# Layer 1 of a two-layer decoder trunk: another order of the projection tiles and V transposes inside a round, and a narrower wait ahead of the scores

**Profiler page.** One profiled execution on the slowest core, in us unless ns is written; L12 is line 12 of the kernel. 1 busy time (PEld: TensorE's weight loads), 2 busy tenths in 40 slices (PEclk: granted clock), 3 DMA queues, 4 the chain that ended last, 5 costly groups with the idle time before them and its releaser, 6 DMA issues.

```text
span 1573.7 us, 23704 instructions; the slowest of 8 cores (1558.4 to 1573.7 us)
## 1 busy us (share of the span) xinstructions
PE 1257.0 (80%) x7584; PEld 584.5 (37%) x7584; DVE 611.8 (39%) x1128; ACT 791.7 (50%) x1324; POOL 230.2 (15%) x212
## 2 busy tenths in 40 slices
PE   0355799888343489999998989989899899898679
PEld 0132355533111234333443444434444444344344
DVE  1030154520344410134454544544545445454733
ACT  3050111144233464455776767767767777676510
POOL 2020100003423222000111110111101111011410
PEclk9655899999576789999999999999999999999579
DMA  9919667643301125021112221121321211202613
GB/s 215 190 16 145 81 141 161 159 97 74 80 40 54 54 68 80 1 41 21 21 22 41 32 31 21 21 31 22 43 29 21 31 21 21 31 1 71 251 62 153
DMA packets 100199, 106.06 MB, mean 67 GB/s; under 512 B 44016, under 2 KB 80112, under 8 KB 100080
## 3 DMA queue, kind: packets, MB, share of 16 engines
q0 software_dynamic: 52368, 44.67, 20.2%
q1 hardware_dynamic: 47712, 59.88, 11.7%
HBM read 124.03 MB, written 25.17 MB: 95 GB/s over the span
## 4 chain that ended last, share of the span: by engine, by line
PE 68%; DMA 10%; ACT 10%; issue 6%; DVE 4%; POOL 2%; ACTq 0%; DVEq 0%; POOLq 0%; SPq 0%
PE bank L1080 30%; DMA arena<-ada_w 7%; PE bank L1120 6%; PE bank L581 5%; PE bank L1150 5%; PE bank L1355 4%; PE bank L799 4%; PE bank L760 3%; PE bank L1090 3%; PE bank L610 3%; DMA arena<-w 2%; ACT arena L1177 1%; PE bank L1107 1%; ACT arena L1197 1%; ACT arena L429 1%
## 5 line engine op out<-in xcount | busy, mean ns | idle before, releaser
L1080 PE MATMUL bank<-hT,arena 128*128 128x512 bf16 x2304 | 574.4, 380 | 0.0
L1080 PEld LDWEIGHTS bank<-hT,arena 128*128 128x128 bf16 x2304 | 207.2, 98 | 230.8 <-issue 28.0
L1197 ACT ACTIVATE arena<-bank 128x512 bf16<-128x512 f32 (+1 forms) x320 | 177.1, 563 | 28.9 <-PE bank L1120 28.7
L1186 ACT ACTIVATE arena<-bank,epsb 128x512 f32<-128x512 f32 x192 | 132.3, 689 | 102.7 <-PE bank L1090 101.1
L1177 ACT ACTIVATE arena<-bank 128x512 bf16<-128x512 f32 x192 | 113.1, 589 | 91.9 <-PE bank L1080 91.9
L1120 PE MATMUL bank<-arena 64*128 64x256 bf16 (+1 forms) x768 | 122.9, 264 | 31.6 <-DVE arena L1257 19.2
L1257 DVE SCALAR_TENSOR_TENSOR arena<-bank,vecs_s,arena 128x512 bf16<-128x512 f32 x96 | 72.1, 751 | 172.4 <-ACT arena L1189 172.4
L1257 DVE SCALAR_TENSOR_TENSOR arena<-bank,gq,arena 128x512 bf16<-128x512 f32 x96 | 72.1, 751 | 171.1 <-ACT arena L1189 171.1
L1305 POOL TENSOR_TENSOR arena<-arena 64x512 f32<-64x512 f32 x64 | 74.4, 1162 | 435.4 <-ACT arena L1208 435.2
L1271 DVE TENSOR_TENSOR arena<-arena 128x512 bf16<-128x512 bf16 x240 | 109.3, 458 | 69.3 <-ACT arena L1197 67.8
L1189 ACT ACTIVATE arena<-arena 128x512 f32<-128x512 f32 x192 | 121.3, 632 | 18.1 <-ACT arena L1186 0.4
(11 more groups left out here) (93 smaller groups left out, 1251.2 us busy)
## 6 DMA issues: line engine op xcount, KB each, us to landing
arena<-w POOLq DMA_DIRECT2D x24, 768.0 KB, 7.2
arena<-ada_w POOLq DMA_DIRECT2D x6, 2048.0 KB, 31.7
arena<-x SPq DMA_DIRECT2D x16, 512.0 KB, 25.8
arena<-wo SPq DMA_DIRECT2D x16, 512.0 KB, 5.3
x_spill<-arena SPq DMA_DIRECT2D x16, 512.0 KB, 2.6
arena<-w POOLq DMA_DIRECT2D x8, 512.0 KB, 8.8
u_bounce<-arena SPq DMA_DIRECT2D x8, 512.0 KB, 3.2
arena<-u_bounce SPq DMA_DIRECT2D x8, 512.0 KB, 5.0
```

Of the source, the lines that this page charges most:

```text
L1080: r = e.matmul(o, lhsT=gsl[g][:, dc, c0:c0 + 128], rhs=h, start=(dc == 0), stop=(dc == 7))
L1186: e.activation(out=sdt[n % 3][:, :], in_=banks[3][:, :], func=AF.Ln, scale=1.0 / 64, bias=epsb[:, 0:1]).then_inc(s_ln, 1)
L1197: e.activation(out=PT[slot][:, 0:tot], in_=banks[4 + RING_SC[p] % 2][:, 0:tot], func=AF.Exp).then_inc(s_exp, 1)
```

**Timings so far.**

| | before |
|---|---|
| median of three runs (lowest, highest) | 1574.47 us (1573.15, 1576.02) |
| the profiled execution | 1575.21 us, span 1573.7 us |
| spans of the eight cores | 1558.4 to 1573.7 us |
| PE busy | 1257.0 us (80%) |
| ACT busy | 791.7 us (50%) |
| DVE busy | 611.8 us (39%) |
| chain that ended last | PE 68%, DMA 10%, ACT 10%, issue 6%, DVE 4% |
| squares on ACT (L1177), mean of one | 589 ns |
| PE idle before the scores (L1120), released by the scaled q or k (L1257), whole span | 19.2 us in 8 waits |

**Reference program.**

```python
proj = h @ w_in                                    # (2048, 1024) @ (1024, 3*3*1024 + 1024)
for g, (window, dilation) in enumerate(DILATED_GROUPS):
    q = rms_norm(qkv[:, :, g, 0], q_norm[g])       # per head of 64
    k = rms_norm(qkv[:, :, g, 1], k_norm[g])
    v = qkv[:, :, g, 2]
    o, lse = dilated_window_group(q, k, v, window, dilation, slopes)
o = sum over g of softmax(lse)[g] * o[g]
return (o * silu(z)) @ w_out
```

**Patch.** Inside each group's 12 slots the order of the tiles becomes v0 q0 v1 q1 v2 q2 v3 q3 k0 k1 k2 k3; before it was v0 q0 q1 v1 q2 q3 v2 k0 v3 k1 k2 k3. The four packs of V transposes of a group, which stood in slots 9 (one), 10 (two) and 11 (one), stand one each in slots 8 to 11. The first score pack of a round, which waited until all 24 q and k tiles of its round were scaled, now waits for the eight of group 0; the first packs of group 1 and of group 2 wait for theirs. The work itself is the same.

```diff
 UNITS = []
 for _g in range(3):
-    UNITS += [("v", _g, 0, 0), ("qk", _g, 0, 0), ("qk", _g, 0, 1), ("v", _g, 0, 1), ("qk", _g, 0, 2), ("qk", _g, 0, 3),
-              ("v", _g, 0, 2), ("qk", _g, 1, 0), ("v", _g, 0, 3), ("qk", _g, 1, 1), ("qk", _g, 1, 2), ("qk", _g, 1, 3)]
+    for _t in range(4):
+        UNITS += [("v", _g, 0, _t), ("qk", _g, 0, _t)]
+    UNITS += [("qk", _g, 1, _t) for _t in range(4)]
...
-VT_AT = {12 * _g + p: [4 * _g + b for b in bs] for _g in range(3) for p, bs in ((9, (0,)), (10, (1, 2)), (11, (3,)))}
+VT_AT = {12 * _g + 8 + _b: [4 * _g + _b] for _g in range(3) for _b in range(4)}
...
-        if p % (2 * NPK) == 0:
-            e.wait_ge(s_qk, 24 * (hp + 1))
+        if p % (2 * NPK) in (0, NP0, NP0 + 2):
+
+            e.wait_ge(s_qk, 24 * hp + 8 * (g + 1))
```

**Estimate beforehand.** The prediction took PE to bound the rounds of layer 1. Stalls removed, 17 + 26 = 43 us, less 8 us back in slot 8 and 7 us of waits for squares, gave -28 us: 1546 us, range 1528 to 1562.

**Outcome.** The kernel now needs 2.7% less time.

The changed kernel takes 1531.99 us (median; 1531.02 to 1532.68) against 1575.24 us for the kernel before on the same chip: a ratio of 0.9726, 95% interval [0.971, 0.9743], 43.3 us less. Faster, as forecast, by more than the 28 us that the sum gave. In experiments 1 and 6 one execution of four was in a slow state, at a lower granted clock on one die, and the times given there are medians of the other three.

What follows compares the result with a forecast made beforehand.

Steps and rivals of the forecast that it cites:

- the 28 us that the sum gave: Whole kernel: -43 + 8 + 7 = -28 us, so 1546 us; faster was given 0.91.
- the wait at the start of a round: First score pack of a round: the narrower wait removes the stall, 17 us counted of 19.2.
- the second pack of transposes in a slot: V transposes in layer 1: one pack a slot removes the double ones, gaining 26 us.
- a new wait of 9.3 us: Slot 8, transposes behind two score packs: about 1.1 us once a round, 8 us back.
- the cut: Round-start term: 19.2 us with the last round, counted as 17 since the drain goes on to wait for ACT.
- ACT in the runs of five q and k tiles: Sum of squares on PE: ACT has no room left, adding 7 us of waits for squares to 8.5.
- ACT falling 2.5 us behind in each run of five: Rival, q and k runs: PE waits 2.5 us in 21 runs, 52 us, ending near 1591 us; slower given 0.05.

Runs made afterwards that it cites:

- experiments 1: The changed kernel with the wide wait put back: a round's first score pack waits for all 24 q and k tiles; 1555.1 us.
- 6: The changed kernel with the old tile order and single transpose packs in slots 9 to 12 of groups 0 and 1, 8 to 11 of group 2; 1522.2 us.

**Why the prediction was right, and where its sum fell short.**

The kernel became faster because two waits of TensorE (PE), the engine that sets the time in layer 1, went away, and little of them came back in another place: the wait at the start of a round, worth 21.3 us, and the second pack of transposes in a slot, worth 30.6 us, against a new wait of 9.3 us. Layer 1 on one core, from its first projection to its first output matmul, took 868.5 us before and 826.8 after. The prediction had this mechanism, and the direction followed from it; its sum of 28 us was short of the 43.3 us measured because every one of its terms was off in size, the last one most.

- **The wait at the start of a round**, where the first score pack waited for the last k tile of the round before. The prediction gave it 17 us: the recorded 19.2 us, cut because the drain, from the last projection to the output projection, waits for ScalarE (ACT) anyway. Narrowing that wait alone, on the kernel before, took 21.3 us off layer 1; widening it again in the changed kernel put 23.1 us on it and made the whole 1555.1 us instead of 1532.0. Counted by slots, the narrowing gained 15.6 us in the first slots of the seven rounds, about the 15.2 recorded there. The drain went from 69.7 to 66.6 us, so of the 3.9 us recorded in it 3.1 were gained, where the cut had left 1.8: the cut was too deep. And 1.5 us came from TensorE's clock, a term that the prediction did not have: behind one of these stops, of 2.57 us, the granted clock fell to 0.64 for the slot that followed, between the levels of 1.2 and 2.4 GHz, and that slot took 4.78 us instead of 3.24. The other 1.1 us are spread over other slots. With the wait widened again three rounds lost 4.7 us in this way, which more than covers the 1.8 us between the two ways of pricing it; with the wait narrowed none did.
- **The second transpose pack of a slot**, waiting for the exponential of the score pack ahead. The prediction gave 26 us for one pack a slot, and 8 us back because one pack, in slot 8, now stands behind two score packs. Putting the transposes back into their old slots cost 21.3 us net. Moving the pack of slot 8 one slot earlier took 9.3 us more off, so the double packs were worth 21.3 + 9.3 = 30.6 us, and the new wait 9.3.
- **Why the double packs were worth more than their recorded waits.** The profile counts a wait from the end of the last matmul. But where nothing stops it, PE starts the next matmul earlier than that: a pack of four transposes lasts 0.38 us and the projection behind it starts 0.22 us after the pack's own start. So such a stop also costs 0.16 us of overlap that no wait row shows. 27.3 us recorded + 21 stops x 0.16 = 30.7 us, against 30.6 measured. The Trainium skill, "TensorE: Matmul & The Clock Gate", section "Step-by-step: what each phase is for", says the same of the engine: the tail of a matmul is hidden behind the next only while another follows. It gives 216 ns from start to start for 512 columns, and the timeline here agrees: 0.21 us from such a matmul to the next, which lasts 0.38. How much is hidden depends on the work behind: a score pack starts 0.31 us after a projection matmul of 0.38, so a stop at a round start costs only 0.07 beyond its row. The new wait in slot 8 shows no such surplus: 10.0 us recorded, 9.3 gained.
- **ACT in the runs of five q and k tiles.** The prediction added 7 us of waits for squares to the 8.5 already there. This is the term that failed most: recorded waits went from 8.5 to 6.7 us, with 1.6 us of bank waits new. With the narrow wait and the old transpose slots, the new order against the old one, nothing else changed, made layer 1 848.1 us against 847.2: 0.9 us instead of 7. The sum of ACT's operations, 2.47 us a tile, did come close to PE's slot, but the estimate counted the waits that the long runs make and not those that went with the old pairs. By slots, 4.4 of the 8.5 us stood in slot 3, behind the pair q0 q1, and are gone; the largest in the new order is 1.9 us in slot 21, in the run of k tiles. And the stops taken away were not needed by ACT to catch up, since putting them back shortened the squares' waits by 1 us or not at all.
- **The sum.** With the measured sizes: 21.3 + 30.6 - 9.3 - 0.9 = 41.7 us, which is the measured 868.5 - 826.8 (the steps follow one another from kernel to kernel, so they close by construction; the other way of pricing the first, 23.1 us, shows how far they depend on each other and on how often the clock falls). The other 1.6 us of the 43.3, a difference between medians of the slowest cores, were not followed up.

What the prediction did not see is what the new order is for. Putting the old order back into the changed kernel cost 17.2 us, and not by longer waits of PE for squares alone, which rose from 6.7 to 9.3 us: the transposes then stood in the slot in which the last V tile is still being projected, and PE waited 15.6 us for its copy, which VectorE (DVE) does in order behind a tile that waits for ACT, and 7.2 us more for a ring bank, in place of the 10.0 us for exponentials; behind one of those stops the clock fell too. With the old order and the single packs one slot later in two of the three groups the kernel took 1522.2 us, as fast as the new order with the pack of slot 8 moved (1523.4). So the order is a precondition for where the transposes stand, not a gain by itself. That the time would end slower, by ACT falling 2.5 us behind in each run of five, was ruled out: the longest single wait for a square was 0.6 us.

**What to carry to other kernels.**

Where one in-order engine sets the time, add up its waits by releaser, ask of each whether the work behind it truly needs what it waits for, and price each near its recorded length: here 15.2 us of recorded stops in the rounds gave 15.6 in their own slots, 27.3 gave 30.6, and 10.0 gave 9.3. Look also at the matmuls behind a long stop, for a fall of the clock. Two uses of the two-bank ring in one slot waited for a reader on another engine here; spread them one a slot, away from slots that already hold two: one pack of transposes behind two score packs waited in slot 8 (10.0 us in seven waits), and not in slot 35, where a PV pass stands between the score packs. Judge parts of a combined change by pairs that differ in one part: here the order of the tiles was worth 0.9 us the wrong way with one placing of the transposes and 17.2 us with another.

**What the runs showed of the hardware that was not expected.**

A stop of some two microseconds in a stream of matmuls can cost part of the clock behind it. Before the change, on core 7, PE was busy for 1.34 of the 3.91 us up to 1140.06 us, with a stop of 2.57 us, and the granted clock of the next 4.78 us was 0.64 of the 2.4 GHz level; with the wide wait put back into the changed kernel it also happened behind a stop of 1.70 us, and with the old order of the tiles put back, behind one of 1.88 us. Behind a stop of 2.20 us (1036.40 us) it did not, and no run here shows which stops it follows. In the kernels without the round-start wait and with V ready for its transposes, no projection matmul was slowed.

Of the profile: the wait rows can understate what a stop of the matmul stream costs. The double transposes were recorded at 27.3 us, and taking them away was worth 30.6 us; from one transpose pack to the next it was 1.67 us in the double slots, as here before the change, and 0.22 us from such a pack to the projection behind it:

```profile
1096.45 0.40 PE L1107 MATMUL bank<-cstb,arena 128*128 128x128 bf16 x4
1098.12 0.38 PE L1107 MATMUL bank<-cstb,arena 128*128 128x128 bf16 x4 [1.27 <-ACT arena L1197]
1098.34 1.03 PE L1080 MATMUL bank<-hT,arena 128*128 128x512 bf16 x4
```

The stop cost 1.67 - 0.22 = 1.45 us, where the row says 1.27.
